# The pooling mixer and its map inside the last third of the gate products, in a two-layer streaming encoder

**Profile.** How to read it: one execution, slowest core, us unless ns; L and a number is a source line. 1 busy time by engine, 2 the same in 40 slices (tenths; PEclk the granted TensorE clock), 3 DMA queues, 4 the chain that set the end, 5 groups by cost and what they waited for, 6 DMA issues and landing times.

```text
span 2121.1 us, 44034 instructions
## 1 busy us (share of the span) xinstructions
PE 2029.8 (96%) x17217; PEld 1776.6 (84%) x17217; DVE 1107.8 (52%) x2213; ACT 875.9 (41%) x1665; POOL 424.8 (20%) x272
## 2 busy tenths in 40 slices
PE   6999998999999999999999998999999999999994
PEld 5888997668999999999998997668878888788873
DVE  4056914546443333334148905555466676766777
ACT  5234322331232222224333222332367777777764
POOL 1334340000000000000435330000052133321352
PEclk9999998999899999999999998999999999999997
DMA  9414222342463242221213321442578888888882
GB/s 327 167 59 134 88 80 80 136 161 72 158 200 115 71 114 80 81 69 59 79 59 122 99 80 60 161 139 80 182 245 288 282 263 297 276 290 280 261 301 97
DMA packets 227502, 328.36 MB, mean 155 GB/s; under 512 B 7806, under 2 KB 150796, under 8 KB 226812
## 3 DMA queue, kind: packets, MB, share of 16 engines
q1 hardware_dynamic: 219072, 303.41, 43.8%
q0 software_dynamic: 5632, 18.41, 2.6%
q10 hardware_dynamic: 2668, 4.71, 0.6%
HBM read 310.29 MB, written 26.16 MB: 159 GB/s over the span
## 4 chain that ended last, share of the span: by engine, by line
PE 89%; DVE 5%; ACT 2%; issue 2%; DMA 1%; POOL 0%; ACTq 0%; DVEq 0%; SPq 0%; POOLq 0%
PE ps L1579 18%; PE ps L1188 17%; PE ps L1542 12%; PE ps L1129 9%; PE ps L1564 5%; PE ps L1517 4%; PE ps L1036 4%; PE ps L1300 2%; PE ps L1058 2%; PE ps L1337 2%; PE ps L1501 2%; PE ps L1364 2%; PE ps L1319 1%; PE ps L1068 1%; PE ps L1482 1%
## 5 line engine op out<-in xcount | busy, mean ns | idle before, releaser
L1188 PE MATMUL ps<-hH,slotsR 128*128 128x272 f32 x1536 | 293.0, 290 | 2.1 <-ACT oT L1792 2.1
L1579 PE MATMUL ps<-hR,wR 128*128 128x272 f32 x2016 | 254.5, 289 | 1.8 <-DVE wR L2381 1.8
L1579 PEld LDWEIGHTS ps<-hR,wR 128*128 128x128 f32 x2016 | 254.2, 189 | 2.0 <-issue 2.0
L1188 PEld LDWEIGHTS ps<-hH,slotsR 128*128 128x128 f32 x1536 | 244.2, 190 | 2.8 <-issue 2.7
L1188 PE MATMUL ps<-hL,slotsR 128*128 128x272 f32 x768 | 223.3, 291 | 0.0
L2381 DVE TENSOR_TENSOR wR<-slots,wR 128x1024 fp32r<-128x1024 f32 (+1 forms) x76 | 82.4, 1085 | 247.4 <-ACT wR L1676 247.4
L1676 ACT ACTIVATE wR<-slots 128x1024 fp32r<-128x1024 f32 (+1 forms) x76 | 71.9, 948 | 284.2 <-PE ps L1579 280.9
L2521 DVE TENSOR_TENSOR w_moreR<-w_more,high 128x512 fp32r<-128x512 f32 x216 | 169.9, 846 | 25.2 <-ACT high L1899 14.3
L1899 ACT ACTIVATE high<-w_more 128x512 fp32r<-128x512 f32 x256 | 156.3, 633 | 49.1 <-PE ps L1542 25.3
L2521 DVE TENSOR_TENSOR slotsR<-slots,high 128x512 fp32r<-128x512 f32 (+1 forms) x208 | 130.9, 684 | 84.1 <-PE ps L1517 60.9
L1129 PE MATMUL ps<-slotsR,hH 128*128 128x250 f32 (+1 forms) x608 | 171.7, 282 | 0.0
(11 more groups left out here) (413 smaller groups left out, 4051.1 us busy)
## 6 DMA issues: line engine op xcount, KB each, us to landing
w_more<-in_moe_w_down SPq DMA_DIRECT2D x32, 1024.0 KB, 5.0
slots<-in_w_in SPq DMA_DIRECT2D x24, 1024.0 KB, 5.2
slots<-in_ada_w SPq DMA_DIRECT2D x19, 1024.0 KB, 7.0
slots<-in_w_in SPq DMA_DIRECT2D x18, 1000.0 KB, 5.2
slots<-in_moe_w_gate SPq DMA_DIRECT2D x16, 1024.0 KB, 5.5
slots<-in_moe_w_up SPq DMA_DIRECT2D x16, 1024.0 KB, 5.1
w_more<-in_moe_w_gate SPq DMA_DIRECT2D x16, 1024.0 KB, 5.3
w_more<-in_moe_w_up SPq DMA_DIRECT2D x16, 1024.0 KB, 5.3
```

The source lines that it names most:

```text
L1188: last = mm(ps[:, 2 * out_pair + a, 0:HALF], w[:, c], r[:, n], start=(k == i == 0), stop=(k == KD - 1 and i == 2))
L1579: last = mm(ps[:, 2 * out_pair + h, 0:HALF], wR[:, buf, a, k * P:(k + 1) * P], rhs(k, b)[:, c], start=(first and k == 0 and i == 0), stop= ...
```

**Old kernel.**

| what | us |
|---|---|
| time, median of 3 runs | 2118.48 (2117.32 to 2121.8) |
| profiled execution, own time | 2122.96 |
| its span | 2121.1 |
| TensorE busy | 2029.8 (96%) |
| VectorE busy | 1107.8 (52%) |
| ScalarE busy | 875.9 (41%) |
| start of the pooling mixer's products to the first score, layer 0 | 333.09 to 357.54, 24.45 |
| the same, layer 1 | 1278.19 to 1302.65, 24.46 |
| products of the 24 gate blocks on the chain, layer 0 | 147.05 |

**Reference program.**

```python
h = rms_norm(x, norm_mix_g) * (1 + sc1) + sh1
z = h @ w_in                       # all mixers' inputs, and gl, the gates' (3 * 1024 columns)
cum_logf = cumsum(logf_all)        # forgetting attention B
# pooling mixer C, four groups of 64 channels, windows 2, 4, 8, 16
pooled = (trailing sum over w rows) / min(pos + 1, w)
zc = (pooled - u) as (t, group, 64)
oc = einsum('btgc,gcd->btgd', zc, pool_w) * pool_scale
gates = sigmoid(gl)
merged = gates[0] * (oa @ w_br_a) + gates[1] * (ob @ w_br_b) + gates[2] * (oc @ w_br_c)
x = x + g1 * (merged @ w_out)
```

**Modification.** The mixer (`mix`) and the map (`map_mixed`) run between the blocks of the last pass of gate products: `mix` of tile g after block g, `map_mixed` of tile g - 1 ahead of it from block 1 on. That pass uses three pairs of banks (0 to 5); bank 6 holds the mixer's output and bank 7 the map's. The map's result no longer lies in oT, which hH2 fills at that time, but in the columns of z where the indexer's queries were (`mixed`), in pieces of 272 columns, and it waits for the stores of the outputs from z (`outs_done`). The second `pooled` buffer, the pooling history and one buffer of attention's turned probabilities move too. The cumulative sums come after the gate products as before, and VectorE's work on them after its work on the mixer; the transposes follow directly, and the seventh group waits for `cum_evac`, as it and the eighth use banks 6 and 7.

```diff
--- before.py
+++ after.py
@@ -372,9 +372,10 @@
         iqT = qk[:, 0:2 * NTOK].rearrange("p (b n) -> p b n", b=2)
         ikT = qk[:, 2 * NTOK:2 * NTOK + KEYS]
         aq = qk[:, 0:3 * NTOK].rearrange("p (b n) -> p b n", b=3)
-        pooled = [qk[0:HD, 0:512], oTf[0:HD, 1024:1536]]
+        pooled = [qk[0:HD, 0:512], qk[0:HD, 1024:1536]]
         poolw = qk[0:HD, 512:1024].rearrange("p (g d) -> p g d", g=4)
-        hist = qk[0:HIST, 1024:1280]
+        hist = hS[0:HIST, :, :].rearrange("p k n -> p (k n)")
+        mixed = [[z[:, 2 * pr + a, IQ:IQ + HALF] for a in range(2)] for pr in range(2)]
         hTf = hT[:, :, :].rearrange("p k n -> p (k n)")
         place["slot2_rest"] = (place["slot2"][0] + KEYS * 2, SLOT * 4 - KEYS * 2)
         bq = sb("bq", [P, 3, NTOK], over="slot2_rest")
@@ -382,10 +383,10 @@
         akT = slots[:, 3, 2 * AW:2 * AW + KEYS]
         mrow_later = slots[:, 3, 0:2 * AW].rearrange("p (j n) -> p j n", j=2)
         ada_slots = [s.rearrange("p (k n) -> p k n", k=4) for s in ada_slots] \
-            + [z[:, 0:4, IQ + P:IQ + P + AW], slots[:, 1, :].rearrange("p (k n) -> p k n", k=4),
+            + [z[:, 0:4, BQ + P:BQ + P + AW], slots[:, 1, :].rearrange("p (k n) -> p k n", k=4),
                hTf[:, KD * NTOK - SLOT:KD * NTOK].rearrange("p (k n) -> p k n", k=4)]
         probs = [[pp[:, i, u, :] for u in range(2)] for i in range(2)]
-        probsT = [[z[:, 0:4, c:c + P] for c in pair_at] for pair_at in ((AQ, AQ + P), (AQ + 2 * P, IQ))]
+        probsT = [[z[:, 0:4, c:c + P] for c in pair_at] for pair_at in ((AQ, AQ + P), (AQ + 2 * P, BQ))]
         recip = z[:, SAMPLE, IQ + P:IQ + 4 * P].rearrange("p (q n) -> p q n", q=3)
         poolm = pp[:, :, :, :].rearrange("p a b n -> p (a b) n")
         zf = z[:, :, :].rearrange("p t n -> p (t n)")
@@ -1191,47 +1192,14 @@
                                 last.then_inc(block_begun, 1)
                     return last
 
-                def gate_blocks(it, h_high):
...
-                    gate_blocks(it, hH)
-
-                pe.wait_ge(hh_moved, KD * (L + 1))
-                gate_blocks(GITER - 1, hH2)
-                pe.wait_ge(g_evac, 24 * (L + 1))
-
-                pe.wait_ge(logf_ready, L + 1)
-                for t in range(SAMPLE):
-                    for s in range(t + 1):
-                        mm(ps[0:BH, 6, t * P:(t + 1) * P], logf[:, s, :], (tri if s == t else ones)[:, :],
-                           start=(s == 0), stop=(s == t))
-                plf = past[:, 960:966]
...
-                pe.wait_ge(poolw_loaded, 80 * (L + 1))
-                for t in range(TILES):
+                def mix(t):
+
+                    if t:
+                        pe.wait_ge(pm_evac, TILES * L + t)
                     r = ROWS[t]
                     for g in range(4):
                         c0 = CU + g * HD
-                        o = ps[0:HD, t, g * P:g * P + r]
+                        o = ps[0:HD, 6, g * P:g * P + r]
                         if t == SAMPLE:
                             mm(o, hist[:, g * HD:(g + 1) * HD], poolm[0:HIST, 3, P + g * DEC:P + (g + 1) * DEC],
                                start=True, stop=False)
@@ -1244,21 +1212,67 @@
                             last = mm(o, z[:, t - 1, c0:c0 + HD], poolm[:, 2, g * P:(g + 1) * P],
                                       start=False, stop=True)
                     last.then_inc(pm_ready, 1)
-                pe.wait_ge(cum_evac, L + 1)
-                for t in range(TILES):
+
+                def map_mixed(t):
+
                     r = ROWS[t]
                     pe.wait_ge(pm_evac, TILES * L + t + 1)
-                    if t >= 2:
-                        pe.wait_ge(po_evac, TILES * L + t - 1)
+                    if t:
+                        pe.wait_ge(po_evac, TILES * L + t)
                     for pr in range(2):
                         for i in range(2):
                             g = 2 * pr + i
-                            last = mm(ps[:, 5 + t % 2, pr * P:pr * P + r], poolw[:, g, :], pooled[t % 2][:, g * P:g * P + r],
+                            last = mm(ps[:, 7, pr * P:pr * P + r], poolw[:, g, :], pooled[t % 2][:, g * P:g * P + r],
                                       start=(i == 0), stop=(i == 1))
                     last.then_inc(po_ready, 1)
 
+                def gate_blocks(it, h_high, npair=4):
+                    for j in range(GBODY):
+                        wh, wl, _ = proj_parts(("gates", L), j)
+                        for f in range(2):
+                            g = 2 * j + f
+                            if g < 2:
+                                pe.wait_ge(is_relu, 16 * L + 14 + 2 * g)
+                            if g >= 3:
+                                pe.wait_ge(g_evac, it * 8 + (24 * L + g - 2))
+                            for k in range(KD):
+                                if f == 0 and k % 4 == 0:
+                                    pe.wait_ge(pw_split, proj_halves(("gates", L), it, j) + k // 4)
+                                last = parts_product(g % npair, wh, wl, h_high[:, k], hL[:, k], k, f, f == 0)
+                            last.then_inc(g_ready, 1)
+                            if npair == 3:
+                                if g == 0:
+                                    pe.wait_ge(g_evac, 24 * L + 2 * 8)
+                                    pe.wait_ge(pool_mats_loaded, 16 * (L + 1))
+                                    pe.wait_ge(poolw_loaded, 80 * (L + 1))
+                                if 1 <= g <= TILES:
+                                    map_mixed(g - 1)
+                                if g < TILES:
+                                    mix(g)
+                    pe.wait_ge(g_evac, it * 8 + (24 * L + 7))
+
+                with pe.Fori(0, GITER - 1) as it:
+                    gate_blocks(it, hH)
+
+                pe.wait_ge(hh_moved, KD * (L + 1))
+                gate_blocks(GITER - 1, hH2, 3)
+                pe.wait_ge(g_evac, 24 * (L + 1))
                 pe.wait_ge(po_evac, TILES * (L + 1))
+
+                pe.wait_ge(logf_ready, L + 1)
+                for t in range(SAMPLE):
+                    for s in range(t + 1):
+                        mm(ps[0:BH, 6, t * P:(t + 1) * P], logf[:, s, :], (tri if s == t else ones)[:, :],
+                           start=(s == 0), stop=(s == t))
+                plf = past[:, 960:966]
+                mm(ps[0:BH, 7, 0:PAST], plf, tri[:, :], start=True, stop=True)
+                mm(ps[0:BH, 7, PAST:PAST + DEC], plf, ones[:, 0:DEC], start=True, stop=False)
+                mm(ps[0:BH, 7, PAST:PAST + DEC], logf[:, SAMPLE, :], tri[:, 0:DEC], start=False, stop=True)\
+                    .then_inc(cum_ready, 1)
+
                 for i, (kind, t) in enumerate(at_groups):
+                    if i == 6:
+                        pe.wait_ge(cum_evac, L + 1)
                     if i >= 8:
 
                         if at_on_act[i - 8]:
@@ -1361,7 +1375,7 @@
                         landed(("pooled", L), 0, 0)
                     pe.wait_ge(pg_evac, 2 * KD * L + i)
                     for k in range(2):
-                        last = mm(ps[:, 6, 0:HALF], wc[:, k, f * P:(f + 1) * P], oT[:, 6 + k, a * HALF:(a + 1) * HALF],
+                        last = mm(ps[:, 6, 0:HALF], wc[:, k, f * P:(f + 1) * P], mixed[k][a],
                                   start=(k == 0), stop=(k == 1))
                         if i == k == 0:
                             last.then_inc(block_begun, 1)
@@ -1792,7 +1806,7 @@
                         A(rel[q % 2][0:ROWS[t], 0:KW[t]], ps[0:ROWS[t], q % 4, 0:KW[t]], ACT.Relu).then_inc(is_relu, 1)
                         q += 1
 
-                def gate_blocks(it):
+                def gate_blocks(it, npair=4):
                     for g in range(2 * GBODY):
                         if g % 2 == 0:
                             j = g // 2
@@ -1801,12 +1815,12 @@
                             elif not isinstance(it, int):
                                 proj_high(("gates", L), it + 1, 0)
                         act.wait_ge(g_ready, it * 8 + (24 * L + g + 1))
-                        A(gT[:, ds(it * 8 + g, 1), :].rearrange("p e (a n) -> p (e a) n", a=2), pair(g % 4), ACT.Sigmoid)\
+                        A(gT[:, ds(it * 8 + g, 1), :].rearrange("p e (a n) -> p (e a) n", a=2), pair(g % npair), ACT.Sigmoid)\
                             .then_inc(g_evac, 1)
 
                 with act.Fori(0, GITER - 1) as it:
                     gate_blocks(it)
-                gate_blocks(GITER - 1)
+                gate_blocks(GITER - 1, 3)
 
                 for i, (kind, t) in enumerate(at_groups):
                     if not at_on_act[i]:
@@ -2252,6 +2266,25 @@
                 for k in range(KD):
                     V.tensor_copy(hH2[:, k, :], hH[:, k, :].bitcast(FP)).then_inc(hh_moved, 1)
 
+                dve.wait_ge(outs_done, 160 * (L + 1))
+                for t in range(TILES + 1):
+                    if t:
```

(53 more changed lines are left out.)

**Outcome.** New time over old: 1.0026, so close to no change.

| kernel | time, median us | ratio to the kernel before (95% interval) |
|---|---|---|
| before (11 runs) | 2122.84 (2117.32 to 2126.07) | |
| changed (11 runs) | 2127.76 (2123.28 to 2131.52) | 1.0026 (1.0016 to 1.0037) |

The account below looks back on a forecast made before the run. TensorE sets the time: per layer, 24.45 us removed against 12.4 us in the loop plus 10.4 to 12.2 from sums to first score. Likeliest 1.2 us gained over two layers: 2117.3 us, range 2113.6 to 2121.4.

Parts of the forecast that it names:

- what bounds the stretch: Gate products to first attention score: TensorE sets the time, with no idle time inside the gate products.
- the new wait: After the cumulative sums: only six of sixteen transpose groups run beside VectorE's chain, then TensorE idles some 3.5 us.
- the inserted work, 12.4 us per layer: Gate loop: mixing keeps 7.3 us, map takes some 5.1 at full clock, lengthening the full loop by 12.4 us.
- lengthen it one for one: Gate loop, already filled by TensorE: the moved mixing and map products add their own time, 12.4 us per layer.
- likeliest case: Both layers together: 1.2 us gained, within a span from 3.3 us gained to 0.3 lost.
- from the sums to the first score, 10.4 to 12.2 us: After the gate products, per layer: 5.9 us, then ten transpose groups in 4.5 us, or 6.3 at half clock.
- what was given back, 24.45 us: Old stretch from sums to first score, per layer: mixing 7.3, map 8.0, transposes 9.1 us.
- map at full clock instead of half: Map moved into the gate loop: some 5.1 us at full clock, against 8.0 with VectorE waits and half clock.
- The way to the other side, 2123 us: Half clock lasts into first score pairs and eleven gate-loop insertions cost 0.2 us each: 2123 us; slower had chance 0.07.

**Why the prediction was wrong.**

The prediction was 2117.3 us, a gain of 1.2 us on the 2118.48 us then known, most likely no change. Measured were 2127.76 us and a ratio of 1.0026, 0.26% slower.

**Main cause.** The moved work costs its full length and its seams where it was put, and had cost less than its length where it had been. TensorE had no idle time in the gate products. From the first inserted product to the last gate product the changed kernel takes 56.6 us in every layer profiled; the seven gate blocks in it take 42.4 us when nothing stands between them. So mixing and map cost 14.2 us per layer there. Their old place gave back 12.35 us: from the last gate product to the first score it is 15.19 us now and was 27.54 (means of four layers). In the old place VectorE's 5.7 us on the cumulative sums ran beside the mixing. With the mixing gone TensorE waits idle for 3.5 us and then runs its transposes at half clock. The difference, 1.9 us per layer or 3.7 us in two, is most of the 5.5 us measured and within their interval (3.4 to 7.9). With mixing and map left out on every engine, the stretch from the first gate product to the first score fell by 13.3 us per layer in the changed kernel, but by only 11.1 in the kernel before. When the sums too were made inside the gate products, so that VectorE worked beside the last block, the kernel took 2119.87 us against 2128.32 for the changed one: the exposed chain is worth 8.5 us, more than the whole loss.

**Right: what bounds the stretch, and the new wait.** The prediction said that the products do not vanish, that VectorE's evacuations are hidden, and that TensorE idles some 3.5 us for VectorE's chain. Measured were 3.49 us, and no waits for VectorE between the gate blocks. It also said that the transposes may run at half clock afterwards; they were granted 0.50.

**Wrong: the inserted work, 12.4 us per layer.** This is the step that failed: "lengthen it one for one". It took the products at the pace that they had in a row and the interruptions as free in the likeliest case. Measured were 14.2 us, 1.8 more. With the map cut into the middle of gate blocks, four more interruptions for the same products cost 0.8 us, 0.2 each; the change has six, which makes 1.2 us (estimate), and on the chain of layer 0 the gate blocks between the pieces are indeed 1.1 us longer (43.5 us for seven). The other 0.7 us lie in the inserted products: they take 13.1 us on that chain instead of 12.4, as the mixing runs in five pieces, and the first pair of a piece takes 0.36 us where a pair inside takes 0.22.

**Wrong in size: from the sums to the first score, 10.4 to 12.2 us.** The likeliest case took about 11.4; measured were about 11.8 (15.19 less 3.4 us for the last sigmoid and the sums). The half clock, which the sum counted by half, came in all four layers profiled. With TensorE kept busy through the wait the first score came 1.1 us earlier per layer.

**Wrong in size: what was given back, 24.45 us.** Both layers of the one profile agreed on it to 0.01 us, but in a second profile of the same kernel layer 1 took 1.4 us less, since TensorE was at half clock there for some 7 us instead of 10. A gain of "map at full clock instead of half" was in part a gain that some executions have anyway.

Together: the prediction had 0.6 us gained per layer, and these three terms, 1.8, 0.4 and 0.35 us (the mean of last product to first score before is 27.54, not 27.9), turn that into 1.9 us lost, which is what was measured. The whole stretch in the profiles is 2.1 us longer; the last 0.3 us lie in the first seventeen gate blocks, the same instructions in both kernels, which began at half clock for 3 to 6.5 us from one layer to the next.

**The way to the other side, 2123 us.** The prediction gave a slower kernel 0.07. Its price of 0.2 us for an interruption was borne out, though no row then known showed it, but it counted eleven where there are six, as map and mixing mostly stand together. Its other half, half clock that lasts from the idle time into the first score pairs, did not add to the time: from the first score to the end of the first value step the changed kernel took 10.6 to 12.2 us, the kernel before 11.8 to 13.1.

**The time itself.** The three runs known of the kernel before had a median of 2118.48 us; eleven had 2122.84. The prediction hung its time on the first number, so 4.4 of the 10.5 us between 2117.3 and 2127.76 are that, and not the change; the sign was wrong all the same.

**A rival that fell.** In the changed kernel's first profile TensorE waited 0.4 and 2.7 us for the weights of the second gate block, in the first profile of the kernel before not at all. A second profile of the kernel before had such a wait of 2.4 us, and a second one of the changed kernel had none and was as slow.

**What to carry to other kernels.**

Work moved into a loop whose engine is already full costs its whole length and its seams there, so it pays only by what its old place gives back: first list which other engine's chain ran beside it there, since that chain becomes the wait. Here it had to move together with what it covered; with the sums moved as well, the ratio was 0.9987 (0.9974 to 1.0001), no longer slower, though a gain is not shown. And a difference of 2 us per layer is best read between two points at full clock that only the change lies between: the two kernels' whole gate products differ by 14.5 us, their last seven blocks by 14.2 in every layer. The Trainium skill, "Perfetto Trace Analysis", section "Optimizing DMA Performance", under "Optimization Strategies", advises to work on the engine that TensorE idles for; here the idle time went when VectorE's chain was started earlier, with not one of its instructions made faster.

**What the hardware showed beyond that.**

An interruption of 128x128 by 128x272 split fp32r products by fp32 products of other shapes cost about 0.2 us (0.8 us for four). The granted clock differs from one execution, or layer, to the next at the same place: 192 equal products took 25.88 us in layer 0 of the kernel before and 24.35 in its layer 1, and the first seventeen gate blocks took 104.5 us (mean) where they began with 3 to 4 us at half clock and 105.6 where these were 6 to 6.5 us, while TensorE was busy without a break in both. An idle time of 3.5 us was followed by half clock in all four layers of the changed kernel's two profiles, and in neither layer of the profile in which fifteen unused products filled it. Half clock also came without such an idle time: in layer 0 of the kernel before the clock fell to 0.50 during the map, where TensorE's longest idle time until then was 0.40 us, and stayed there for some 10 us, with TensorE busy for 8.50 of 9 us (344 to 353 us).
